# Differential attention's epilogue: its scaling on GpSimd, and the causal masks behind both score tiles of a step

### What does this kernel compute?

```python
def block(i):
    s = jnp.einsum('bhmqd,bhmkd->bhmqk', qb, k) * scale + bias[None, :, None]
    s = jnp.where(dist >= 0, s, -jnp.inf)
    p = jax.nn.softmax(s, axis=-1)
    a = p[:, :, 0] - lam * p[:, :, 1]
    return jnp.einsum('bhqk,bhkd->bhqd', a, v)
...
do = diff_attention(dq, dk_, dv_, lam)
do = rmsnorm(do, diff_subln[l]) * (1.0 - lam_init)
y_diff = do.reshape(B, S, DIFF_V_W).astype(x.dtype) @ w_diff_out[l]
```

### What does the change do?

Three things are edited.

1. `dve_diff_epi4` is gone from VectorE. Its work is done by GpSimd behind the power: one multiplication of `d_o` (128x512) by `d_rms`, spread over 128 columns each, in place, and one by the norm's weight, into `d_n`. Each waits for the instruction before it. The second also waits for the transposition that last read this `d_n` buffer, as epi4 did.
2. GpSimd now reads and writes `d_o` later, so epi2 of block e waits for GpSimd's last instruction of block e-1 (`d_nrm`).
3. The masks are a function of their own, called for both units behind the scores of both.

With epi4 gone, epi1 stands directly behind epi3 of the block before, where a head ends. `d_scl` is a new semaphore for GpSimd's first multiplication.

```diff
@@ pool_diff
             pool.tensor_tensor(out=t.d_rms[:, :], in0=t.d_vr[:, :], in1=t.nhalf[:, 0:4], op=ALU.pow).then_inc(s.d_pow, 1)
+            pool.wait_ge(s.d_pow, e + 1)
+            pool.tensor_tensor(out=t.d_o[:, :, :], in0=t.d_o[:, :, :],
+                               in1=t.d_rms[:, :].rearrange("p (a b) -> p a b", b=1).to_broadcast([128, 4, 128]),
+                               op=ALU.mult).then_inc(s.d_scl, 1)
+            pool.wait_ge(s.d_scl, e + 1)
+            if e >= 2:
+                pool.wait_ge(s.d_dt[e % 2], 16 * (e // 2))
+            pool.tensor_tensor(out=t.d_n[e % 2][:, :, :], in0=t.d_o[:, :, :],
+                               in1=t.sublnB[:, :].rearrange("p (a b) -> p a b", a=1).to_broadcast([128, 4, 128]),
+                               op=ALU.mult).then_inc(s.d_nrm, 1)
@@ pe_diff_scores, pe_diff_mask
+    if j < 0:
+        i.then_inc(s.d_sc, 1)
+
+
+def pe_diff_mask(pe, t, s, g):
+    qb, kt = UNITS[g % NU]
+    j = kt - 4 * qb
     if j >= 0:
         for m in range(2):
-            i = pe.matmul(banks[m][:, off:off + 128], lhsT=t.idb[:, :], rhs=t.umask[:, :], start=False, stop=True)
-    i.then_inc(s.d_sc, 1)
+            i = pe.matmul(t.ps[2 * (g % 2) + m][:, 128 * j:128 * j + 128], lhsT=t.idb[:, :], rhs=t.umask[:, :], start=False,
+                          stop=True)
+        i.then_inc(s.d_sc, 1)
@@ pe_diff
             pe_diff_scores(pe, t, s, 2 * p + 1)
+            pe_diff_mask(pe, t, s, 2 * p)
+            pe_diff_mask(pe, t, s, 2 * p + 1)
@@ dve_diff_epi2
     dve.wait_ge(s.d_oall, e + 1)
+    if e:
+        dve.wait_ge(s.d_nrm, e)
...
@@ dve_diff_epi4
-    dve.wait_ge(s.d_pow, e + 1)
-    if e >= 2:
-        dve.wait_ge(s.d_dt[e % 2], 16 * (e // 2))
-    for j in range(4):
-        i = dve.scalar_tensor_tensor(out=t.d_n[e % 2][:, j, :], in0=t.d_o[:, j, :], scalar=t.d_rms[:, j:j + 1],
-                                     in1=t.sublnB[:, :], op0=ALU.mult, op1=ALU.mult)
-    i.then_inc(s.d_nrm, 1)
@@ dve_diff
-    for p in range(8 * NS + 3):
+    for p in range(8 * NS + 2):
...
-        if epi_at(p - 3) is not None:
-            dve_diff_epi4(dve, t, s, epi_at(p - 3))
```

More of the change, by code:

```diff
@@ L1422, in dve_diff_epi3 @@
                       op1=ALU.add).then_inc(s.d_var, 1)
-def dve_diff_epi4(dve, t, s, e):
-    dve.wait_ge(s.d_pow, e + 1)
-    if e >= 2:
-        dve.wait_ge(s.d_dt[e % 2], 16 * (e // 2))
-    for j in range(4):
-        i = dve.scalar_tensor_tensor(out=t.d_n[e % 2][:, j, :], in0=t.d_o[:, j, :], scalar=t.d_rms[:, j:j + 1],
-                                     in1=t.sublnB[:, :], op0=ALU.mult, op1=ALU.mult)
-    i.then_inc(s.d_nrm, 1)
 def dve_diff(dve, t, s):
@@ L1980, in semaphores @@
     s.d_z, s.d_mset, s.d_pj, s.d_ev, s.d_sc, s.d_exp, s.d_pv = (one(n) for n in ("d_z", "d_mset", "d_pj", "d_ev", "d_sc", "d_exp", "d_pv"))
-    s.d_e, s.d_oall, s.d_o_, s.d_sq, s.d_var, s.d_pow, s.d_nrm = (one(n) for n in ("d_e", "d_oall", "d_o_", "d_sq", "d_var", "d_pow", "d_nrm"))
+    s.d_scl, s.d_e, s.d_oall, s.d_o_, s.d_sq, s.d_var, s.d_pow, s.d_nrm = (one(n) for n in ("d_scl", "d_e", "d_oall", "d_o_", "d_sq", "d_var", "d_pow", "d_nrm"))
     s.d_tr, s.d_dst, s.d_ali, s.d_dt = one("d_tr"), one("d_dst"), two("d_ali"), two("d_dt")
```

### What does the profiler show before the change?

One profiled execution on the slowest core, in us unless ns is written; L12 is line 12 of the kernel. 1 busy time (PEld: TensorE's weight loads), 2 busy tenths in 40 slices (PEclk: granted clock), 3 DMA queues, 4 the chain that ended last, 5 costly groups with the idle time before them and its releaser, 6 DMA issues.

```text
span 2421.2 us, 38982 instructions; the slowest of 8 cores (2407.2 to 2421.2 us)
## 1 busy us (share of the span) xinstructions
PE 2262.9 (93%) x13888; PEld 1131.9 (47%) x13888; DVE 1038.5 (43%) x1842; ACT 837.9 (35%) x1247; POOL 258.2 (11%) x273
## 2 busy tenths in 40 slices
PE   4899999999999999899999998799999999999986
PEld 3344444443444444455555555344444444444433
DVE  3423143356656566634444444222226432255255
ACT  4410101145555555355456666111115401100122
POOL 1000000021111111211011111000003000000021
PEclk8899999999999999999999999899999999999988
DMA  9865553831031402212222325977852224230002
GB/s 219 115 81 76 70 77 47 108 50 18 10 59 39 70 19 32 34 46 30 30 32 32 32 32 64 181 178 197 214 173 43 35 36 70 35 53 14 5 26 114
DMA packets 148842, 169.24 MB, mean 70 GB/s; under 512 B 46696, under 2 KB 127592, under 8 KB 144048
## 3 DMA queue, kind: packets, MB, share of 16 engines
q0 software_dynamic: 111088, 85.01, 27.6%
q1 hardware_dynamic: 37568, 81.74, 11.1%
HBM read 226.56 MB, written 20.97 MB: 102 GB/s over the span
## 4 chain that ended last, share of the span: by engine, by line
PE 84%; DVE 6%; DMA 3%; issue 3%; ACT 2%; POOL 1%; DVEq 0%; another core or an unknown queue 0%; SPq 0%; POOLq 0%; ACTq 0%
PE psum L587 12%; PE psum L559 12%; PE psum L565 12%; PE psum L894 9%; PE psum L1535 5%; PE psum L891 4%; PE psum L1522 4%; PE psum L1273 4%; PE psum L1322 3%; PE psum L1300 3%; PE psum L1277 2%; PE psum L1551 2%; PE psum L1586 2%; DMA xs<-x 2%; PE psum L430 1%
## 5 line engine op out<-in xcount | busy, mean ns | idle before, releaser
L559 PE MATMUL psum<-hT,wA 128*128 128x512 bf16 x1408 | 334.2, 380 | 9.1 <-DMA wA<-w_ffn_in 6.5
L617 ACT ACTIVATE sa<-psum 128x512 bf16<-128x512 f32 x176 | 104.7, 596 | 674.5 <-PE psum L559 674.5
L565 PE MATMUL psum<-hT,wA 128*128 128x512 bf16 x1408 | 333.1, 379 | 0.0
L627 DVE TENSOR_TENSOR actb<-psum,sa 128x512 bf16<-128x512 f32 x176 | 121.4, 691 | 479.2 <-PE psum L565 468.9
L587 PE MATMUL psum<-actb,wB 128*128 128x512 bf16 x1408 | 317.9, 385 | 2.0 <-DVE actb L627 2.0
L636 DVE SCALAR_TENSOR_TENSOR xT<-psum,gatef,xT 128x512 f32<-128x512 f32 x256 | 191.7, 750 | 125.9 <-PE psum L587 112.0
L587 PEld LDWEIGHTS psum<-actb,wB 128*128 128x128 bf16 x1408 | 139.4, 99 | 179.3 <-issue 24.9
L1374 ACT ACTIVATE d_P<-psum,abias 128x1024 bf16<-128x1024 f32 x200 | 185.5, 983 | 107.6 <-PE psum L1308 63.0
L559 PEld LDWEIGHTS psum<-hT,wA 128*128 128x128 bf16 x1408 | 136.9, 98 | 174.6 <-issue 12.8
L565 PEld LDWEIGHTS psum<-hT,wA 128*128 128x128 bf16 x1408 | 138.0, 98 | 166.8 <-issue 1.1
L1322 PE MATMUL psum<-d_V,d_P 128*128 128x129 bf16 x2176 | 153.9, 223 | 17.6 <-DVE d_oall L1402 17.6
(11 more groups left out here) (153 smaller groups left out, 2665.2 us busy)
## 6 DMA issues: line engine op xcount, KB each, us to landing
m_g<-ret_sp SPq DMA_DIRECT2D x32, 1024.0 KB, 6.1
wA<-w_ffn_in POOLq DMA_DIRECT2D x20, 1024.0 KB, 17.5
wC<-w_cond POOLq DMA_DIRECT2D x14, 1024.0 KB, 11.7
wB<-w_ffn_out POOLq DMA_DIRECT2D x10, 1024.0 KB, 17.5
m_din<-diff_sp SPq DMA_DIRECT2D x12, 768.0 KB, 8.1
xs<-x SPq DMA_DIRECT2D x16, 512.0 KB, 11.7
ret_sp<-r_gst SPq DMA_DIRECT2D x16, 512.0 KB, 2.8
out<-ost SPq DMA_DIRECT2D x16, 512.0 KB, 2.7
```

What stands on the lines that cost most here:

```text
L559: a = pe.matmul(pa[:, :], lhsT=wa[:, kc, ft * 128:(ft + 1) * 128], rhs=t.hT[:, kc, tsl(tb)], start=kc == 0, stop=kc == KC - 1)
L565: b = pe.matmul(pb[:, :], lhsT=wb[:, kc, ft * 128:(ft + 1) * 128], rhs=t.hT[:, kc, tsl(tb)], start=kc == 0, stop=kc == KC - 1)
L627: dve.tensor_tensor(out=t.actb[c % 2][:, ft, tsl(tb)], in0=t.ps[2 + n % 2][:, :], in1=t.sa[n % 2][:, :], op=ALU.mult).then_inc(s.f_act[i], 1)
```

### How fast was the old version?

| | |
|---|---|
| median of 3 runs | 2418.5 us (2417.82 to 2419.63) |
| the profiled execution | 2422.73 us, its slowest core's span 2421.2 us |
| spans of the 8 cores | 2407.2 to 2421.2 us |
| attention stage on that core | 1034.9 us (first scores) to 1518.0 us (last PV) |
| busy over the span | PE 93%, PEld (weight loads) 47%, DVE 43%, ACT 35%, POOL 11% |
| the chain that ended last | PE 84%, DVE 6%, DMA 3%, issue 3%, ACT 2%, POOL 1% |
| mean granted TensorE clock | 0.974 |

### Did it help?

Run time went down by 1.0%.

| | before | after |
|---|---|---|
| median time in the comparison | 2419.07 us (4 runs) | 2393.61 us (3 runs, 2392.96 to 2395.56) |
| spans of the 8 cores, one execution | 2407.2 to 2421.2 us, mean 2413.1 | 2385.8 to 2394.0 us, mean 2389.8 |
| first scores to last PV, median of the cores | 480.5 us | 457.6 us |
| last PV to the first retention matmuls of the merge's second block, mean of the cores | 37.4 us | 36.5 us |

The ratio is 0.9895, 95% interval 0.9876 to 0.9915. The forecast was 2393.2 us, so the time came out 0.4 us above it, within the likeliest case's own range.

What follows compares the result with a forecast made beforehand. PE was taken as the attention stage's bound, idling mainly for emptied accumulators at head changes. 16.9 + 12.3 - 7.6 + 2.0 + 2.7 - 1.0 = 25.3 us off 2418.5 gave 2393.2 us; 8-in-10 range 2384 to 2409.

Steps and rivals of the forecast that it cites:

- likeliest case: Whole kernel: the forecast of 2393.2 us, own range 2387 to 2400 us, chance 0.61.
- Emptying ahead of everything: Seven changes of heads: accumulators emptied 2.46 us earlier, so 16.9 of PE's 17.6 us of waits go.
- The clock: Behind the changes of heads: falls of PE's granted clock vanish with the long waits, 12.3 us won.
- The new wait: VectorE's d_o waits for GpSimd at changes of heads, making step 4's evacuation late for PE: 7.6 us lost.
- epi4 gone elsewhere: Step 9 of heads 3 to 7: evacuation no longer queued behind epi4, 0.4 us each, 2.0 us won.
- The masks: Diagonal steps: joined masks save 0.21 us each, mostly lost where second scores wait for an exponential; net 2.7 us won.
- the pair of steps 10 and 11: Diagonal steps 10 and 11 of a head: masks' gain estimated at 0.15 us for the pair.
- the losses at the late pairs: Steps 18, 19, 0, 1 of neighbouring heads: 0.4 us lost per change; head 7's last PV 1.2 us later.
- head 0's first pair: Steps 0 and 1 of head 0: bias matmuls lengthen the steps, so the masks' gain is kept there.
- The end of the stage: Last block's d_n comes 1.5 us later, delaying m_g1's load, for which PE idles: 1.0 us lost, between 0 and 1.5.
- The sum: Whole kernel: all won and lost terms together, 25.3 us off the median of 2418.5 us.
- The signs: Trace features listed beforehand as showing the forecast right or wrong: wait lengths, granted clock, GpSimd's times, stage about 24 us shorter.

Runs made afterwards that it cites:

- the order alone: Kernel before with only the accumulators' emptying (epi1) put ahead of epi4 on VectorE, which still does the scaling; 2399.15 us, ratio 0.9916.
- the experiment: Kernel before with two idle GpSimd multiplications behind the last power, so the merge's weight loads start later and m_g1's load stays; 2416.1 us, one execution.
- the run with two buffers: Changed kernel with two buffers for d_o, so epi2 waits only for GpSimd's work on the block before the last; 2394.29 us, ratio 0.9887.
- the longer GpSimd: Changed kernel with GpSimd's last multiplication done twice, each waiting for the one before; 2414.33 us, ratio 0.9969.
- the combined kernels: Changed kernel with a head's first epi2 and epi3 one step later, early m_g1 and m_din loads, masks joined in selected steps (0.9873) or none (0.9918).

### Why was the prediction right, point by point?

- **Emptying ahead of everything: right.** 16.9 us were to go; 17.6 became 0.9 on core 7, and the order alone brought 20.8 us of stage with the clock behind it. What is left stands in three waits of up to 0.5 us instead of seven of 0.15.
- **The clock: right in mechanism, the term too large.** All 12.3 us were taken as won, and no stretch behind a change of heads is below 1.00 now. But in steps 3 to 5 of heads 1 to 7, where all the changes of heads lie, PE's time outside its waits was 80.6 us before on core 1 and 79.2 on core 7, and it is 69.5 in the change without the masks: 11.1 and 9.7 us won. Core 1, whose rows the prediction used, was one of three cores with six falls; the other five had five. The margin was thin too: 1.4 us more per wait brought four of seven falls back.
- **The new wait: right in mechanism, much too dear.** In the same steps, without the masks' part, the waits other than those for the accumulators grew from 2.8 to 7.3 us, so 4.5 us, where 7.6 were booked. The evacuation waits that stood there before were not taken off. With the masks joined it is 6.0 us, since step 4 then waits for what the masks save. The single waits of heads 3 to 6 are 0.98 to 1.04 us, 1.2 predicted; those of heads 1 and 2 0.5, 0.8 predicted. GpSimd took 3.78 us from the power's start to VectorE's restart, against 3.96 worked out: the multiplication by the repeated column took 1.03 us, not 1.27; the second took exactly the 1.27 of the earlier trace rows.
- **The three together: 16.9 + 12.3 - 7.6 = 21.6 us, and 21.9 measured in steps 3 and 4 on core 7.** That these meet is in part luck. On this core the terms were 16.7, 9.7 and 4.5: the clock was booked 2.6 us too high and the wait 3.1 too dear.
- **epi4 gone elsewhere: right.** Step 9 gives 1.8 us, 2.0 predicted.
- **The masks: wrong by 3.7 us.** 2.7 us were to be won; in the changed kernel 1.0 is lost. The 0.21 us per step, the pair of steps 10 and 11 (0.14, 0.15 predicted) and the losses at the late pairs are as worked out (step 1 of the later heads +0.3, steps 18 and 19 together +0.07, head 7's end +1.1 against 1.2). Two terms were missed. The first is head 0's first pair: PE is at the lower clock there, and with the joined masks it stays so for longer, +1.9 us. The prediction says that the heads with bias matmuls keep their gain there, 0.4; its sum has only 0.2 us for this pair and the next three changes of heads together, without saying how, and these three came to a loss of 0.1. The second is step 4's 0.21 us of heads 1 to 7, 1.5 in all, booked as won where the evacuation wait that the same prediction had found takes it: a step that ends in a wait for another engine can't be shortened by PE.
- **The end of the stage: the term failed.** 1 us was to be lost. The wait for `m_g` is 10.4 us in the mean of the cores, 11.2 before, and the way from the last PV to the merge's second block 36.5 instead of 37.4. One execution can't tell so little: by the other runs the same wait is 9.5 and 10.4 us with the old end, and 10.6 to 11.1 with the new one. So no loss of 1 us is seen, and no gain is shown either. The load is issued up to 1.4 us later, but only 0.7 in the mean, because before SP had issued it as late on some cores; and the weight loads, starting 2.7 us later, leave it more of the DMA (1.5 to 3.2 us for 3.3 by the experiment). The row it rested on, 13.94 us, was also that of the core with the longest of eight such waits (8.6 to 14.3 by the starts of the matmuls).
- **The sum.** 25.3 us predicted; 25.5 between the medians, but 23.3 between the mean spans of the profiled executions. The heads' changes and step 9 came out at 23.7 against 23.6, the masks 3.7 us short, and the end's loss of 1.0 did not show. The stage was to be 26.3 us shorter by these terms ("about 24" in the list of signs) and is 22.9. The slowest core, which is what the medians time, gained more than the mean core did. So the distance of 0.4 us between forecast and time is no measure of the terms.
- **The signs.** Of those named for being right, the clock behind the changes of heads and a stage about 23 us shorter came, and for the most part the seven waits (0.8 to 1.0 us in five heads, 0.5 in two) and GpSimd's 1.27 (of one of its two multiplications). The waits for L1422 reach 0.5 us, not 0.3, and the wait for `m_g` did not grow. One sign of being wrong came too: 36 short waits of scores for ScalarE, against 32 diagonal pairs.

The rule on the shared read port, the Trainium skill, "SBUF — State Buffer", section "Who interferes with whom", held where it was applied: with the two engines kept apart by the wait, L1435 took 692 ns and GpSimd's multiplication 1268. By the run with two buffers, where they meet, the one that starts while the other runs gets longer, GpSimd's up to 1.81 us behind L1432 and the square 1.57 behind GpSimd's, and the one that came first (L1432, 0.74) does not: what the rule says would happen does.

### What carries over to other kernels?

Where an engine idles for an instruction that stands behind a slow round trip in another engine's queue, move that instruction ahead of the round trip first; here two swapped calls brought nine tenths of what the whole change did to the stage. Before booking a gain on an engine, find the next wait of that engine in the same step: what lies in front of a wait for someone else is given back there. A wait on a single buffer may also keep two engines from slowing each other, so removing it wants its price taken from both.

### What did the runs show of the hardware that was not expected?

- None of PE's 56 waits of 0.5 to 1.2 us behind the changes of heads came with a fall of the clock in the changed kernel. Of the 56 waits of 2.3 to 2.65 us before 43 did, and of the 56 with the longer GpSimd (most of them 1.9 to 2.5 us) 32. At another place the clock fell on two of eight cores behind waits of no more than 0.60 and 0.61 us. The length of the last wait alone does not decide.
- At the stage's start, at the lower clock (0.50), a wait of 0.62 us goes with a rise some 3.5 us later on seven of eight cores and costs 1.9 us there, and 0.3 on the eighth, where the clock rose on time.
- A square of 128x512 on VectorE takes 0.69 us alone and 1.57 when it starts while GpSimd's multiplication runs, which itself goes from 1.27 to as much as 1.81 when it starts while a VectorE instruction with two SBUF inputs runs.
- In the two profiled executions of the combined kernels on one chip, cores 2 and 3 ran at a granted clock of 0.81 for some 160 us of the merge stage, while cores 0 and 1 of the same die were at 1.00; four more executions there had such a longer pair. The cause is open.
